# Expert weights in 2 MiB pieces instead of 1 MiB pieces, in a ring of 11 slots

**Profiler page.** How to read it: one execution, slowest core, us unless ns; L and a number is a source line. 1 busy time by engine, 2 the same in 40 slices (tenths; PEclk the granted TensorE clock), 3 DMA queues, 4 the chain that set the end, 5 groups by cost and what they waited for, 6 DMA issues and landing times.

```text
span 2607.1 us, 25097 instructions
## 1 busy us (share of the span) xinstructions
PE 2254.0 (86%) x9986; PEld 1447.1 (56%) x9986; DVE 846.1 (32%) x1453; ACT 572.5 (22%) x829; POOL 301.0 (12%) x519
## 2 busy tenths in 40 slices
PE   6999889999898999899999995997777877777774
PEld 5646667787777887786887772332222222322221
DVE  3356556323556235655444224100000000100002
ACT  4202443323323222324122221110100001000002
POOL 0031000000442003430000000111111111111110
PEclk9999999999999999999999997999999999999997
DMA  4222222233212332224544558999999999999998
GB/s 169 71 67 79 73 65 81 73 97 97 81 57 81 105 97 72 74 81 154 188 159 129 186 180 354 411 412 414 415 415 415 413 414 415 415 413 414 410 412 315
DMA packets 139437, 584.94 MB, mean 224 GB/s; under 512 B 20208, under 2 KB 22384, under 8 KB 85952
## 3 DMA queue, kind: packets, MB, share of 16 engines
q1 hardware_dynamic: 117008, 526.56, 52.4%
q10 hardware_dynamic: 12288, 37.17, 3.8%
q0 software_dynamic: 10032, 19.66, 2.8%
HBM read 560.78 MB, written 39.85 MB: 230 GB/s over the span
## 4 chain that ended last, share of the span: by engine, by line
PE 54%; DMA 31%; DVE 7%; ACT 3%; issue 2%; POOL 1%; SPq 1%; ACTq 0%; DVEq 0%; POOLq 0%
PE bank L605 30%; DMA mem<-w_up 15%; DMA streamed<-w_up 13%; PE bank L626 10%; PE bank L822 6%; PE bank L730 2%; DMA mem<-x_rows,mem 2%; ACT parts L945 1%; DVE parts L1243 1%; PE bank L777 1%; PE bank L716 1%; SPq L409 1%; DMA mem<-x 1%; DVE mem L1422 1%; PE bank L781 1%
## 5 line engine op out<-in xcount | busy, mean ns | idle before, releaser
L605 PE MATMUL bank<-parts 128*128 128x512 f32 x3648 | 870.0, 399 | 20.3 <-ACT mem L1076 6.3
L605 PEld LDWEIGHTS bank<-parts 128*128 128x128 f32 x3648 | 696.0, 192 | 174.4 <-issue 10.4
L822 PE MATMUL bank<-mem 128*64 128x512 f32 (+1 forms) x892 | 413.9, 613 | 105.6 <-DMA mem<-w_up 72.5
L1243 DVE TENSOR_TENSOR parts<-mem,parts 128x1024 fp32r<-128x1024 f32 (+1 forms) x208 | 259.6, 1249 | 688.6 <-ACT parts L945 686.8
L823 PE MATMUL bank<-mem 128*64 128x512 f32 (+1 forms) x884 | 411.9, 615 | 0.0
L945 ACT ACTIVATE parts<-mem 128x1024 fp32r<-128x1024 f32 (+1 forms) x208 | 218.1, 1050 | 836.0 <-PE bank L605 520.2
L822 PE MATMUL bank<-streamed,mem 128*64 128x512 f32 x676 | 322.4, 625 | 76.9 <-DMA streamed<-w_up 56.7
L823 PE MATMUL bank<-streamed,mem 128*64 128x512 f32 x684 | 326.8, 626 | 0.0
L822 PEld LDWEIGHTS bank<-mem 128*64 128x64 f32 x892 | 120.8, 143 | 363.9 <-issue 344.2
L626 PE MATMUL bank<-parts 128*128 128x512 f32 x1152 | 265.4, 392 | 3.1 <-DVE parts L1243 3.1
L822 PEld LDWEIGHTS bank<-streamed,mem 128*64 128x64 f32 x676 | 92.2, 143 | 281.6 <-issue 273.0
(11 more groups left out here) (239 smaller groups left out, 1783.7 us busy)
## 6 DMA issues: line engine op xcount, KB each, us to landing
mem<-w_down SPq DMA_DIRECT2D x75, 1024.0 KB, 29.1
mem<-w_gate SPq DMA_DIRECT2D x70, 1024.0 KB, 27.9
mem<-w_up SPq DMA_DIRECT2D x69, 1024.0 KB, 28.2
mem<-w_in SPq DMA_DIRECT2D x136, 512.0 KB, 3.5
streamed<-w_up SPq DMA_DIRECT2D x59, 1024.0 KB, 28.8
streamed<-w_gate SPq DMA_DIRECT2D x58, 1024.0 KB, 28.5
streamed<-w_down SPq DMA_DIRECT2D x53, 1024.0 KB, 28.8
mem<-w_o SPq DMA_DIRECT2D x32, 512.0 KB, 3.7
```

The source lines that it names most:

```text
L605: last = nc.tensor.matmul(banks[bank + f][:, :], lhsT=ww[:, kk, f * P:(f + 1) * P], rhs=xx[:, k, :], start=k == 0 and i == 0, stop=k == CK ...
L822: nc.tensor.matmul(bank[0:R, :], lhsT=weights[0], rhs=first, start=k == 0, stop=k == ks - 1)
L1243: V.tensor_tensor(low, at(RING + n % SLOTS * CHUNK, width), high.bitcast(F32), ALU.subtract) \
```

**Timings so far.**

| what | value |
|---|---|
| time, median of 3 runs | 2610.23 us |
| the profiled execution's own time | 2608.97 us |
| its span in the trace | 2607.1 us |
| TensorE matmul busy (PE) | 2254.0 us, 86% |
| VectorE / ScalarE / GpSimd busy | 846.1 / 572.5 / 301.0 us |
| queue q1 (SyncE's and its kind) | 117008 packets, 526.56 MB |
| queue q0 (GpSimd's indirect DMAs and others) | 10032 packets, 19.66 MB |
| 1 MiB expert pieces, issue to landing | 27.9 to 29.1 us, x384 |

**Reference program.**

```python
SEQ, D_MODEL, N_EXPERTS, D_EXPERT = 512, 2048, 32, 512
# grp: the best group of a token; e_idx: its two best experts in the group
eid = (grp[:, None] * EXP_PER_GROUP + e_idx).reshape(-1)
order = jnp.argsort(eid)
tok = order // TOPK_EXP
xs = t[tok]
sizes = jnp.bincount(eid, length=N_EXPERTS).astype(jnp.int32)
a = lax.ragged_dot(xs, w_gate, sizes)     # w_gate, w_up: (32, 2048, 512)
u = lax.ragged_dot(xs, w_up, sizes)
y = lax.ragged_dot(jax.nn.silu(a) * u, w_down, sizes)   # w_down: (32, 512, 2048)
y = y * gate.reshape(-1)[order][:, None].astype(y.dtype)
return jax.ops.segment_sum(y, tok, num_segments=n).reshape(b, s, d)
```

**Modification.** A piece of expert weights becomes 2 MiB, 16 KB contiguous per partition (E_CK 8 instead of 4). An expert has 6 pieces (4 of gate and up, 2 of down) instead of 12, and the ring has 11 slots of 2 MiB instead of 23 of 1 MiB. A step of gate and up now has 16 pairs of matmuls, a step of down the matmuls of two of the four rows f, and `e_done` rises 4 times in a tile instead of 8. The loads ahead are regrouped: 2 pieces in the panel wo2, 2 in wo3, 4 at the end of the front, 2 after the stores of x1, 1 after the tables of the routing. The rows of xg are transposed with a stride of 8 instead of 4 so that they meet the new order of the weights. The loads of the final gain move to another slot.

```diff
--- before.py
+++ after.py
@@ -45,11 +45,12 @@
 CHUNK = CK * 512
 SLOTS = 4
 SPLIT_SLOTS = 2
-E_CK = 4
+E_CK = 8
 E_CHUNK = E_CK * D_EXP
 E_IN = 2 * KD // E_CK
-E_CHUNKS = E_IN + D_EXP // P
-E_STEPS = E_IN // 2 + D_EXP // P
+E_CHUNKS = E_IN + 2
+E_DOWN = 2
+E_STEPS = E_IN // 2 + E_DOWN
 HALF = D // 2
 PANEL_GATE = 4 * 512
 R = 64
@@ -209,7 +210,7 @@
         act_h, actT = act_all[0:R], at(TAB + P, 4, R)
         square = at(MOE + 3 * HALF, 4, T)
         yfin = [at(U + t * D, D) for t in range(NT)]
-        fin_square = [x1[:, 1, :], x1[:, 2, :], x1[:, 3, :], at(RING, D)]
+        fin_square = [x1[:, t, :] for t in range(NT)]
 
         def slot_in_mem(start):
             return mem[:, start:start + E_CHUNK]
@@ -217,18 +218,14 @@
         def slot_in_parts(start):
             return streamed[:, start:start + E_CHUNK]
 
-        u_slots = [slot_in_mem(U + i * E_CHUNK) for i in range(4)]
-        high_slots = [slot_in_parts(HIGH + i * E_CHUNK) for i in range(4)]
-        low_slots = [slot_in_parts(LOW + i * E_CHUNK) for i in range(4)]
-        split_slots = [slot_in_parts(W_PARTS + i * E_CHUNK) for i in range(2)]
-        ring_slots = [slot_in_mem(RING + i * E_CHUNK) for i in range(2)]
-        x1_slots = [slot_in_mem(YATT + i * E_CHUNK) for i in range(4)]
-        e_ring = u_slots + [s for i in range(4) for s in (high_slots[i], low_slots[i])] + ring_slots + split_slots + \
-            x1_slots + [slot_in_mem(MOE + 3 * HALF), slot_in_mem(WORK), slot_in_mem(WORK + E_CHUNK)]
+        u_slots = [slot_in_mem(U + i * E_CHUNK) for i in range(2)]
+        merged_slots = [slot_in_parts(part + i * E_CHUNK) for i in range(2) for part in (HIGH, LOW)]
+        x1_slots = [slot_in_mem(YATT + i * E_CHUNK) for i in range(2)]
+        e_ring = u_slots + merged_slots + [slot_in_mem(RING), slot_in_parts(W_PARTS)] + x1_slots + [slot_in_mem(WORK)]
         E_SLOTS = len(e_ring)
-        LAST_USES = N_EXP * E_CHUNKS - E_SLOTS
-        gfb = e_ring[LAST_USES % E_SLOTS]
-        assert E_CHUNKS <= LAST_USES % E_SLOTS and E_CHUNK == D
+        LAST_USES = N_EXP * E_CHUNKS - E_SLOTS + 1
+        gfb = e_ring[LAST_USES % E_SLOTS][:, 0:D]
+        assert E_CHUNKS <= LAST_USES % E_SLOTS
 
 
         w_loaded = [sem(f"w_loaded{s}") for s in range(SLOTS)]
@@ -312,7 +309,7 @@
         cur = [TAB + 3 * P]
         posp, over_k = route(2, NT, N_EXP), route(N_EXP, T // R - 1)
         assert cur[0] <= TAB + 3 * P + T
-        cur = [MOE + 3 * HALF + E_CHUNK]
+        cur = [MOE + 3 * HALF + D]
         slot_u, n_u, s_u = route(2 * NT).bitcast(U32), route(2 * NT).bitcast(U32), route(2 * NT).bitcast(U32)
         turned_u = route(2 * NT).bitcast(U32)
         n_f, s_f = route(2 * NT), route(2 * NT)
@@ -405,7 +402,8 @@
                     w, rows = (w_gate, w_up)[c % 2], c // 2 * E_CK * P
                     src = w[bass.ds(expert, 1), rows:rows + E_CK * P, :].rearrange("e (p k) n -> p (e k n)", p=P)
                 else:
-                    src = w_down[bass.ds(expert, 1), :, :].rearrange("e (p k) n -> p k (e n)", p=P)[:, c - E_IN, :]
+                    src = w_down[bass.ds(expert, 1), :, :].rearrange("e (p c k) n -> p c (e k n)", p=P, c=E_DOWN)
+                    src = src[:, c - E_IN, :]
                 sp.dma_start(e_ring[slot], src).then_inc(e_loaded[slot], 16)
 
             def load_ahead(n):
@@ -417,29 +415,25 @@
                 for g in range(chunks):
                     if name == "wo2" and g in (2, 6):
                         sp.wait_ge(merged_ready, 16)
-                        load_ahead(g // 4 * 2)
-                        load_ahead(g // 4 * 2 + 1)
+                        load_ahead(g // 4)
                     load(start + g, width, w[g * CK * P:(g + 1) * CK * P, c0:c0 + width])
             start, _, _ = PANEL["wo3"]
-            for g in (2, 4, 6):
-                sp.wait_ge(chunks_done, start + g)
-                load_ahead(g + 2)
-                load_ahead(g + 3)
+            sp.wait_ge(chunks_done, start + 4)
+            load_ahead(2)
+            load_ahead(3)
             sp.wait_ge(low_ready, len(SPLIT))
             sp.wait_ge(chunks_done, FRONT)
-            for n in range(10, 16):
+            for n in range(4, 8):
                 load_ahead(n)
             sp.wait_ge(squared, 4 + 4 * NT)
             sp.wait_ge(x1T_ps, KD)
             sp.wait_ge(x1_stored, 16 * NT)
             sp.wait_ge(sum_stored, 16 * (NT - 1))
             sp.wait_ge(yb_sent, 16)
-            for n in range(16, 21):
+            for n in range(8, 10):
                 load_ahead(n)
-            sp.wait_ge(table_ps, 1)
-            load_ahead(21)
             sp.wait_ge(slots_ready, 1)
-            load_ahead(22)
+            load_ahead(10)
 
             for n in range(E_SLOTS, N_EXP * E_CHUNKS):
                 tile, c = (n - E_SLOTS) // E_CHUNKS, (n - E_SLOTS) % E_CHUNKS
@@ -882,9 +876,8 @@
             def transpose_rows(g):
 
                 for kk in range(4):
-                    cols = g * E_CK * P + kk
-                    last = nc.tensor.transpose(banks[2 + g][:, kk * P:(kk + 1) * P],
-                                               xg[:, cols:cols + (P - 1) * E_CK + 1:E_CK], ident)
+                    row = g * 4 + kk
+                    last = nc.tensor.transpose(banks[2 + g][:, kk * P:(kk + 1) * P], xg[:, row:HALF:E_CK], ident)
                 last.then_inc(xgT_ps, 1)
 
             def expert_tile(tile, slots, landed):
@@ -895,7 +888,7 @@
                         pe.wait_ge(e_loaded[slots[c]], landed[c])
                     for j in range(E_CK):
                         cols = slice(j * D_EXP, (j + 1) * D_EXP)
-                        rows = xgT[:, q % 2 * E_CK + j, q // 2, :]
+                        rows = xgT[:, j, q, :]
                         last = pair(banks[0], E_CK * q + j, KD, (rows, rows), e_ring[slots[2 * q]][:, cols],
                                     e_ring[slots[2 * q + 1]][:, cols])
                     last.then_inc(e_done, 1)
@@ -910,12 +903,14 @@
                 last.then_inc(actT_ps, 1)
                 pe.wait_ge(actT_sb, tile + 1)
                 for f in range(4):
-                    w, rows = e_ring[slots[E_IN + f]], actT[:, f, :]
-                    pe.wait_ge(e_loaded[slots[E_IN + f]], landed[E_IN + f])
+                    c, rows = E_IN + f // E_DOWN, actT[:, f, :]
+                    w = e_ring[slots[c]][:, f % E_DOWN * D:(f % E_DOWN + 1) * D]
+                    pe.wait_ge(e_loaded[slots[c]], landed[c])
                     for i in range(2):
                         last = pair(banks[4 + i], f, 4, (rows, rows), w[:, i * 512:i * 512 + 512],
                                     w[:, HALF + i * 512:HALF + i * 512 + 512])
-                    last.then_inc(e_done, 1)
+                    if f % E_DOWN == E_DOWN - 1:
+                        last.then_inc(e_done, 1)
 
             pe.wait_ge(xg_loaded, 16)
             for g in range(2):
```

**Forecast.** The expert stage was taken as bound by the saturated DMA stream of 384 MiB of weights. Rate -4, start +7 and tail +3 us made +6 us, trimmed for what the ring may hide to 2614 us, range 2603 to 2624.

**Outcome.** Run time went up by 0.93%.

| kernel | time, median | range | ratio to before, 95% interval |
|---|---|---|---|
| before | 2609.21 us | 2607.39 to 2610.56 | |
| with the change | 2633.35 us | 2628.13 to 2639.66 | 1.0093 [1.0081, 1.0106] |

The change costs 24 us, 0.93%. The predicted time was 2614 us, with a range of 2603 to 2624, so the measured one lies 9 us above the range. The profiled execution of the change took 2632.27 us, with a span of 2630.5 us.

A forecast was written before the change was run, and what follows sets the result against it.

The forecast's parts named there:

- Which transfers are on the path: Expert stage: gathers and scatters take about 10 us of a tile's 30 us and stay off the path, even at double.
- The stream as the pace of the stage: Expert stage: DMA engines set the pace, share 1.02 at 413 to 414 GB/s, with TensorE busy some 78% of the time.
- Rate: Steady weight stream: 16 KB packets instead of 8 KB gain 0 to 1% of some 970 us, likeliest 0.4%, minus 4 us.
- Start: Beginning of the expert stage: later refill, smaller ring and slower first gather together cost plus 7 us.
- Tail: After the last gate and up pieces land: 16 pairs instead of 8 remain before SiLU and down, plus 3 us.
- later refill: Start of the expert stage: the first step is 16 pairs instead of 8, so the refill comes about 3 us later.
- smaller ring: Start of the expert stage: 22 instead of 23 MiB held, so 1 MiB more is left to load, 2.5 us.
- slower first gather: Start of the expert stage: the first gather, 8.06 us, shares engines with packets twice as long, 1 to 2 us more.

**Why the prediction was wrong.**

The main cause of the measured outcome is that the small indirect gather of token rows became the pace of each tile: beside 16 KB packets it lands 15.3 us after issue instead of 10.4, and TensorE waits 138 us for it in 800 us, where it did not before. With the gather issued ahead of the scatter and all else as in the change, the kernel took 2608.9 us instead of 2633.4, while the same edit left the kernel before as it was (2610.9 us).

- **Which transfers are on the path: this step failed.** The prediction said that gathers and scatters take about 10 us of a tile's 30 us and stay off the path, even at double. That compared the duration with the whole tile. What counts is the time from the earliest issue to the need: the gather is issued behind the scatter, after the down step, and needed when the 32 matmul pairs of gate and up are done, 13.8 us after they begin at 0.43 us a pair. The gather goes out 4.1 us after gate and up begin. Before, with 10.4 us to landing, that made 14.5 us: at TensorE's own speed it was already 0.7 us late (the trace has waits of 1.1 and 0.9 us for it, ahead of the transposes at 1643 and 1667 us), and the waits for weights hid it later. With the change 4.1 and 15.4 us make 19.5 us, and TensorE stood idle for 5.6 us from 2112.7 us on, with a gather that took well under double. With 8 KB packets in the same 2 MiB pieces the gather landed in 10.7 us. The Trainium skill, "DMA: Bandwidth & Descriptors", section "Queues, rings and completion order", says that each DMA engine takes its queues in turn, a whole packet at a time. If its packets are those that the profile counts, a gather's packets wait longer when the others are longer, and the two landing times agree with that. The length of the packets is not all of it: with the gather out ahead of the scatter it landed in 10.7 us among 16 KB packets too.
- **The clock: not thought of.** TensorE's granted clock was 1.00 ahead of the idle stretch, 0.50 from 2118 to 2122 us, which is 1.2 instead of 2.4 GHz, and 1.00 again from 2128 us. Behind the wait the eight transposes took 1.97 us instead of 1.23 (the value of the kernel before), and then pairs of the down step took 0.85 us each instead of 0.43: 7 of the 16 in this tile, 3 to 7 in almost every other one, 4 most often. Together that adds some 2 to 4 us to a loop which has to end before the next gather can go out. The Trainium skill, "TensorE: Matmul & The Clock Gate", Part 1, gives the same two levels, for an idle and a busy array. With the wait filled by needless matmuls the mean clock of the stage was 0.98 instead of 0.87, the first tiles took 28.3 to 29.6 us instead of 30.5 to 31.6, and the kernel took 2613.8 us, though the gather still needed 15.4 us: most of the loss needs both, the late gather and the slow clock behind it.
- **The stream as the pace of the stage: true before in the long run, false after.** The prediction added starts, bytes and tails to a saturated stream. But even before, the first tiles ran at 24 us each, at TensorE's own speed, on what was loaded ahead, and TensorE was busy 75.4 of the 80 us from 1620 us; only when that was used up did the stream set the pace. The prediction looked at the later windows alone, where TensorE is busy 78% of the time. With the change a tile took some 31 us from the first on, and 33 us were lost by the fifth. That is also what the stream needs for a tile (12.58 MB at the 402 GB/s of its queue are 31.3 us), so TensorE never caught up. The stream ended at about 2568 us, as it did with the gather issued ahead of the scatter, and some 8 us earlier than in the kernel before. But TensorE was at work until 2600.5 us, and the sum was read at 2607.1 us, where with the gather issued ahead it was read at 2580.1. The DMA share was 1.01 from 1620 to 2500 us: it shows that requests were outstanding, not that they were awaited.
- **Rate: right in sign, too small.** Predicted 0 to 1%, likeliest 4 us. The mean rose from 414 to 420 GB/s, 1.4%. In time: with 2 MiB pieces and 8 KB packets the kernel took 2619.8 us, with 16 KB packets and the gather out of the way 2608.9 us, a difference of 11 us. That the whole of it is the rate is not shown, since the two kernels also differ in the place of the gather; the stream ended at about 2581.5 us in the first and 2568 us in the second.
- **Start: about right. Tail: too small.** Predicted plus 7 us for the start, of them 3 for the later refill, 2.5 for the smaller ring and 1 to 2 for a slower first gather, and plus 3 us for the tail. With 2 MiB pieces of 8 KB packets, where neither rate nor gather changed, the kernel was 11.3 us slower than the one before, where these terms without the gather make 8.5. Its first refill of a gate piece was issued at 1612.7 instead of 1609.8 us, 2.9 us later, and its stream ended about 6 us later (2581.5 against 2575.5 us), near the 5.5 of refill and ring. From there to the read of the sum it took 13.1 us instead of 8.1, 5 us more where 3 had been said. These are readings of one execution of each. The first gather beside 16 KB packets took 3.0 us longer, where 1 to 2 had been said.

One can go from the kernel before to the change in three steps: plus 11 us to 2 MiB pieces with 8 KB packets, minus 11 to 16 KB packets with the gather ahead of the scatter, plus 24 for the gather put back behind the scatter. That these add up to the 24 measured is no proof, since each step starts where the last one ends. The prediction had 8.5 of the first, 4 of the second, and of the third only the 1 to 2 us of the first gather.

What stays open: how much of the 11 us belongs to the ring, to the steps and to the pieces each, as none of them was changed alone, and how much of the 24 us would come back if the gather landed in 10.7 us among 16 KB packets and kept its place behind the scatter. A kernel with 2 MiB pieces, 8 KB packets and the gather ahead was not run.

**What to carry to other kernels.**

Compare a side transfer with the time from its earliest possible issue to its need, not with the period of the loop, and do that at the speed which the engine would have if nothing else held it. When the bulk stream's packets grow, look first at every small DMA that shares the engines with it; one that has nothing to spare is the next bottleneck. Moving its issue ahead, off the loop that it closes, took the loss away here, and in the kernel before it cost nothing that shows (2610.9 against 2608.5 us, within the noise).

**What the runs showed of the hardware.**

- Beside a saturated weight stream, 16 KB packets instead of 8 KB lengthened the gather from 10.4 to 15.3 us and the scatter from 9.4 to 11.9 us; with 8 KB packets in 2 MiB pieces they took 10.7 and 9.7 us. Issued ahead of the scatter instead of behind it, the gather took 10.7 us among 16 KB packets and 8.4 us among 8 KB ones.
- The same packets raised the mean of the stage from 414 to 420 GB/s, with the DMA share at 1.02 and 1.01.
- 24 needless matmuls in each tile, where TensorE would have stood idle, made the kernel with the change some 19 us faster (2613.8 against 2633.4 us); the mean granted clock from 1620 to 2500 us was 0.98 instead of 0.87.
